# Four expert steps placed in half 0's PEER query blocks, and half of the first top lists placed in half 1

## What was changed

Half 0's PQ blocks 3 to 6 now take an expert step each, so slots, FOUR, FIRST_PE and WIDE move by eight. For that, the turn of h2 to rows (four groups of transposes and copies) comes ahead of the scores, the scores of the two token tiles get buffers of their own, and only the 16 lists of the first tile are made in the PQ blocks. The 16 lists of the second tile follow the dot products of groups 7 to 22, which are steps of half 1's first blocks (Q1 to XC). Routing 0 comes after the first two lists, routing 1 moves into the PQ blocks, and most others keep their block. The sub-key load moves from PQ block 0 to block 2 in half 0. New waits on the lists stand where half 1 writes over the scores.

```diff
-FOUR = ((152, 188),)
+FOUR = ((160, 196),)
-FIRST_PE = 206
+FIRST_PE = 214
-NUV0, NUV1, WIDE = 7, 17, 212
+NUV0, NUV1, WIDE = 7, 17, 220
-TICKS = [int(hf == 1 and (kind, i) not in NO_STEP) for hf, kind, i in SEQ]
+EARLY_STEPS = tuple((PQ, i) for i in (3, 4, 5, 6))
+TICKS = [int((kind, i) not in NO_STEP if hf else (kind, i) in EARLY_STEPS) for hf, kind, i in SEQ]
-ROUTE_TICK = {1: 0, 2: 1, 3: 7, 4: 12, 5: 13, 6: 15, 7: 50, 8: 58, 9: 66, 10: 69, 11: 71, 12: 74}
+ROUTE_TICK = {1: 2, 2: 8, 3: 11, 4: 16, 5: 17, 6: 19, 7: 51, 8: 58, 9: 66, 10: 73, 11: 75, 12: 78}
+LATE_LISTS = {7 + j: 16 + j for j in range(16)}
...
-        SCORES = rows_of(24, 2 * PH * TT, NK)
-        SUBT = rows_of(56, 16, NK)
+        SCORES = [[rows_of(24, 16, NK), rows_of(56, 16, NK)], [rows_of(24, 16, NK), rows_of(32, 16, NK)]]
+        SUBT = [rows_of(32, 16, NK), rows_of(56, 16, NK)]
...
# TensorE, PQ blocks
+                        if hf == 0 and m < 2:
+                            to_tokens(2 * m)
+                            to_tokens(2 * m + 1)
...
-                for g in range(8):
+                for g in range(0 if hf else 4, 8):
+                    to_tokens(g)
...
# ScalarE, attention(hf) and half(hf)
+                if hf:
+                    act.wait_ge(top_done, 5 * 32)
                 exps(0)
...
+                if hf:
+                    act.wait_ge(top_done, 5 * 16)
                 head_squares(hf, K1, NQK * hf + 8, K[hf], root=0)
...
# VectorE, expert steps
                         for j in LISTS_OF[g]:
                             top_list(1, j, 32 + j)
+                        if g in LATE_LISTS:
+                            top_list(0, LATE_LISTS[g], LATE_LISTS[g])
...
# VectorE, PQ blocks
-                    if hf == 0:
+                    if hf == 0 and m < 14:
                         dve.wait_ge(sc_done, m + 1)
-                        for tt in range(TT):
-                            top_list(0, 16 * tt + m, TT * m + tt)
+                        top_list(0, m, m)
...
-                    if (hf, m) == (0, 5):
-                        dve.wait_ge(top_done, 5 * 4)
+                    if (hf, m) == (0, 1):
                         routing(0)
                 if hf == 0:
-                    gate_weights(0)
-                    dve.wait_ge(top_done, 5 * 32)
-                    dve.wait_ge(tok_xpose, 4)
+                    tile_wait(dve, NO[0, PQ, 7], 1)
                     rms_scale(4, X[1], lambda k: col("norm1", k))
-                    dve.wait_ge(tok_copy, 10)
+                    for m in (14, 15):
+                        dve.wait_ge(sc_done, m + 1)
+                        top_list(0, m, m)
```

More of the change, by code:

```diff
@@ L514, in _ @@
                     sp.dma_start(kv_dram, flat(20, int((16 + E) * T))).then_inc(kv_stored, 16)
-                if (kind, i) == (PQ, 0):
+                if (hf, kind, i) in ((0, PQ, 2), (1, PQ, 0)):
+                    sp.wait_ge(kv_stored, 16)
                     sp.wait_ge(mix_ml, NML * (hf + 1))
-                    sp.dma_start(SUBT, a["sub_t"].rearrange("c (m n) -> c m n", n=NK)).then_inc(sub_loaded, 16)
+                    sp.dma_start(SUBT[hf], a["sub_t"].rearrange("c (m n) -> c m n", n=NK)).then_inc(sub_loaded, 16)
                 if (hf, kind, i) == (0, PQ, 3):
@@ L1037, in half @@
                     residual_blocks(WO2, 7, lambda k: mixed(hf, k), ready=mixed_ready, order=MIXED_ORDER)
-                pe.wait_ge(sub_loaded, 16 * (hf + 1))
+                if hf:
+                    pe.wait_ge(sub_loaded, 32)
                 def side_scores(m):
@@ L1043, in side_scores, with to_tokens @@
                         pe.wait_ge(sc_done, 16 * hf + m - 1)
+                    elif hf == 0:
+                        pe.wait_ge(tok_copy, 3 + m)
+                        pe.wait_ge(sub_loaded, 16)
                     for tt in range(TT):
                         mm = pe.matmul(PS[:, 4 + m % 2, tt * P:(tt + 1) * P], QUERY[:, m % 8, tt * P:(tt + 1) * P],
-                                       SUBT[:, m, :], start=True, stop=True, **LAX)
+                                       SUBT[hf][:, m, :], start=True, stop=True, **LAX)
                     mm.then_inc(sc_mm, 1)
[L1049 to L1061, removed]
-                if hf == 0:
-                    rms_sum(4, 6)
-                    rms_sum(4, 7)
-                pe.wait_ge(sc_done, 16 * (hf + 1))
-                for g in range(8):
+                def to_tokens(g):
                     src, tt, part = H if g < 4 else X[hf], g % 4 // 2, g % 2
@@ L1073, in half @@
                     mm.then_inc(tok_xpose, 1)
+                m = 0
+                for i in range(8):
+                    n = NO[hf, PQ, i]
+                    for t in weights_block(n, h, fresh=KT * (4 * hf + 3) if i == 0 else None, steps=False):
+                        if hf == 0 and m < 2:
+                            to_tokens(2 * m)
+                            to_tokens(2 * m + 1)
+                        if hf == 0 and m == 2:
+                            side_scores(0)
+                        if m >= (1 if hf else 2):
+                            side_scores(m - 1)
+                        if hf == 0 and 6 <= m < 14:
+                            rms_sum(4, m - 6)
+                        m += 1
+                        if t == 0:
+                            for _ in range(TICKS[n - 1]):
+                                next(experts_pe)
+                side_scores(15)
+                pe.wait_ge(sc_done, 16 * (hf + 1))
+                for g in range(0 if hf else 4, 8):
+                    to_tokens(g)
                 if hf == 0:
@@ L1543, in score_copy, with token_copy @@
                     act.wait_ge(sc_mm, 16 * hf + m + 1)
-                    act.activation(SCORES.rearrange("p (t m) n -> p t m n", m=16)[:, :, m, :],
-                                   PS[:, 4 + m % 2, 0:T].rearrange("p (t n) -> p t n", n=NK),
-                                   ACT.Copy).then_inc(sc_done, 1)
+                    for tt in range(TT):
+                        copied = act.activation(SCORES[hf][tt][:, m, :], PS[:, 4 + m % 2, tt * P:(tt + 1) * P], ACT.Copy)
+                    copied.then_inc(sc_done, 1)
+                def token_copy(g):
+                    act.wait_ge(tok_xpose, 10 * hf + g + 1)
+                    if g < 8:
+                        dst = (H2 if g < 4 else XSTAGE)[hf][:, g % 4 // 2, 512 * (g % 2):512 * (g % 2) + 512]
+                    else:
+                        dst = gate2[:, 512 * (g - 8):512 * (g - 8) + 512]
+                    act.activation(dst, PS[:, 4 + g % 2, :], ACT.Copy).then_inc(tok_copy, 1)
                 if hf == 0:
@@ L1555, in half @@
                     act.activation(QUERY[:, m % 8, :], out_tile(n, t), ACT.Copy).then_inc(evac_sem(n, t), 1)
-                    if m:
+                    if hf == 0 and m < 2:
+                        token_copy(2 * m)
+                        token_copy(2 * m + 1)
+                    if hf == 0 and m == 2:
+                        score_copy(0)
+                    if m >= (1 if hf else 2):
                         score_copy(m - 1)
-                    if hf == 0 and m >= 8:
-                        if m == 8:
+                    if hf == 0 and 4 <= m < 12:
+                        if m == 4:
                             act.wait_ge(x_loaded, 32)
-                        rms_square(4, X[1], m - 8)
+                        rms_square(4, X[1], m - 4)
                     if t:
@@ L1565, in half @@
                         settle()
-                    if (hf, m) == (0, 7):
+                    if (hf, m) == (0, 4):
                         gate_exps(0)
+                    if (hf, m) == (0, 14):
+                        ready_for_soft()
+                        rms_root(4)
                 score_copy(15)
[L1569 to L1578, removed]
+                for g in range(*((0, 8) if hf else (4, 10))):
+                    token_copy(g)
             act.wait_ge(par_loaded, 16)
@@ L1601, in top_list @@
             def top_list(hf, j, n):
-                sc = SCORES[:, j, :]
+                sc = SCORES[hf][j // 16][:, j % 16, :]
                 v8, i8 = TOPV[hf][:, 16 * j:16 * j + 16], TOPI[hf][:, 16 * j:16 * j + 16]
@@ L1617, in routing @@
                 lists_v, lists_i = TOPV[hf], TOPI[hf]
-                if hf:
-                    dve.wait_ge(top_done, 5 * (32 + 2 * it + 2))
+                dve.wait_ge(top_done, 5 * (32 * hf + 2 * it + 2))
                 if item:
@@ L1909, in half @@
                     dve.wait_ge(x_stored, 16)
+                    dve.wait_ge(tok_copy, 10)
                     dve.tensor_copy(UC[:, :, 0:2], ucarry[:, :, :]).then_inc(carried, 1)
@@ L2205, in half @@
                 for m in range(16):
-                    if hf == 0:
+                    if hf == 0 and m < 14:
                         dve.wait_ge(sc_done, m + 1)
-                        for tt in range(TT):
-                            top_list(0, 16 * tt + m, TT * m + tt)
```

(15 more changed lines are left out.)

## What the kernel has to compute

```
def peer(h, w_q, sub_keys, expert_u, expert_v):
    q = (h @ w_q)                            # 8 heads x 2 halves of 128
    scores = einsum('bshpc,hpnc->bshpn', q, sub_keys)      # 16 lists of 128 scores a token
    top_s, top_i = lax.top_k(scores, 16)                   # "top list"
    cand_s = top_s[..., 0, :, None] + top_s[..., 1, None, :]   # 16 x 16 sums a head
    best_s, best_pos = lax.top_k(cand_s, 16)               # "routing" of a head
    gate = softmax(best_s)
    ...
    act = gelu(einsum('td,tkd->tk', x, expert_u[idx]))     # "dot products"
    y = einsum('tk,tkd->td', gate * act, expert_v[idx])    # "accumulate"
x = x + gate2 * y
```

## Where the time went without the edit

| | |
|---|---|
| time, median of 3 runs | 2542.51 us (2541.02 to 2544.3) |
| span of the profiled execution | 2541.8 us |
| PE busy | 2091.1 us, 82% |
| VectorE (DVE) busy | 1749.3 us, 69% |
| ScalarE (ACT) busy | 677.4 us, 27% |
| DMA, mean | 314 GB/s, 798.33 MB |
| chain that ended last | PE 62%, DVE 18%, DMA 11%, issue 6% |

### One profiled run, no edit

The page is one execution under the profiler, slowest core; times in us unless marked ns, Lnnn a source line. Parts: engine busy times, 40 slices in busy tenths (PEclk is TensorE's granted clock), DMA queues, the critical chain, the costliest instruction groups (busy, mean ns, idle before and its releaser), DMA issues.

```text
span 2541.8 us, 26110 instructions
## 1 busy us (share of the span) xinstructions
PE 2091.1 (82%) x8858; PEld 1575.4 (62%) x8858; DVE 1749.3 (69%) x3682; ACT 677.4 (27%) x1578; POOL 779.6 (31%) x541
## 2 busy tenths in 40 slices
PE   8999999999999999999999989997555545354454
PEld 6887788887878888777888868885111212121121
DVE  5751230001437789787787978777999999999987
ACT  2104312102442422772231235532111111111110
POOL 0000000000001244444443422135646556455552
PEclk9999999999999999999999999998767777777777
DMA  6764454443246799999999987588999999999997
GB/s 267 276 261 134 141 195 150 149 151 131 100 152 233 274 385 401 361 377 377 412 421 421 414 317 277 201 330 342 422 421 422 421 421 422 421 396 421 422 421 301
DMA packets 115012, 798.33 MB, mean 314 GB/s; under 512 B 13344, under 2 KB 16544, under 8 KB 19520
## 3 DMA queue, kind: packets, MB, share of 16 engines
q0 software_dynamic: 74736, 540.57, 52.1%
q1 hardware_dynamic: 40144, 256.09, 27.1%
HBM read 790.27 MB, written 6.34 MB: 313 GB/s over the span
## 4 chain that ended last, share of the span: by engine, by line
PE 62%; DVE 18%; DMA 11%; issue 6%; ACT 2%; POOL 2%; DVEq 0%; SPq 0%; POOLq 0%; ACTq 0%
PE PS L637 48%; DMA reg<-in_expert_uv,experts 4%; DVE uv L1668 4%; PE PS L634 4%; DMA ring<-in_expert_uv,experts 4%; DVE acc L1697 3%; DVE reg L1668 2%; DMA uv<-in_expert_uv,experts 2%; PE PS L610 2%; DVE ring L1668 2%; PE PS L804 1%; POOL reg L583 1%; DMA out<-reg 1%; PE PS L808 1%; PE PS L794 1%
## 5 line engine op out<-in xcount | busy, mean ns | idle before, releaser
L637 PE MATMUL PS<-reg,ring 128*128 128x256 f32 x6016 | 1347.9, 383 | 28.1 <-ACT reg L1182 8.5
L637 PEld LDWEIGHTS PS<-reg,ring 128*128 128x128 f32 x6016 | 1142.9, 192 | 201.1 <-issue 42.3
L583 POOL DMA_INDIRECT uv<-in_expert_uv,experts x333 | 522.2, 1568 | 1533.7 <-DVE experts L1650 797.4
L1697 DVE SCALAR_TENSOR_TENSOR acc<-uv,coef,acc 128x1024 f32<-128x1024 f32 x267 | 343.0, 1285 | 9.5
L610 PE MATMUL PS<-uv,spare 128*128 128x512 f32 x252 | 163.6, 800 | 171.3 <-ACT spare L1109 166.0
L1668 DVE CUSTOM_DVE_ANT_0 uv<-uv,h_tok 128x1024 f32<-128x1024 f32 x226 | 267.4, 1219 | 22.2 <-DMA uv<-in_expert_uv,experts 22.1
L610 PE MATMUL PS<-reg,spare 128*128 128x512 f32 x212 | 141.8, 819 | 121.0 <-ACT spare L1109 115.7
L1120 ACT ACTIVATE acts<-dots 128x2 f32<-128x2 f32 (+2 forms) x185 | 37.6, 203 | 743.7 <-DVE dots L1668 743.6
L610 PEld LDWEIGHTS PS<-uv,spare 128*128 128x128 f32 x252 | 60.7, 255 | 273.7 <-issue 273.7
L610 PEld LDWEIGHTS PS<-reg,spare 128*128 128x128 f32 x212 | 52.1, 259 | 208.2 <-issue 208.2
L583 POOL DMA_INDIRECT reg<-in_expert_uv,experts x107 | 145.2, 1357 | 104.7 <-PE PS L610 62.2
(11 more groups left out here) (280 smaller groups left out, 2085.4 us busy)
## 6 DMA issues: line engine op xcount, KB each, us to landing
ring<-in_weights SPq DMA_DIRECT2D x228, 1024.0 KB
uv<-in_expert_uv,experts POOLq DMA_INDIRECT x333
kv_half<-reg SPq DMA_DIRECT2D x1, 2052.0 KB, 10.9
reg<-kv_half SPq DMA_DIRECT2D x1, 2052.0 KB, 16.8
reg<-in_sub_t SPq DMA_DIRECT2D x2, 1024.0 KB
x_tokens<-reg SPq DMA_DIRECT2D x2, 1024.0 KB, 4.2
reg<-in_expert_uv,experts POOLq DMA_INDIRECT x107, 24.9
uv<-x_tokens POOLq DMA_DIRECT2D x3, 512.0 KB
```

The lines of the kernel that those rows point to most:

```text
L583: gp.indirect_dma_start(UV[r], None, a["expert_uv_2"], bass.IndirectOffsetOnAxis(ap=experts[:, e % 256:e % 256 + 1], axis=0))\
L637: mm = pe.matmul(out_tile(n, t), w[:, t * P:(t + 1) * P], mv, start=first and k == order[0], stop=last and k == order[-1])
L1697: dve.scalar_tensor_tensor(acc[:, :], v, c, acc[:, :], ALU.mult, ALU.add).then_inc(acc_done, 1)
```

## On the chip

New time over old: 1.0067, so slower.

The changed kernel takes 2560.98 us (median of 4 runs, 2559.01 to 2562.23) against 2542.95 us before: a ratio of 1.0067, 95% interval 1.0054 to 1.0080, so 18 us slower. The profiled execution took 2558.7 us against 2541.8.

The account below looks back on a forecast made before the run. Bounds: TensorE's weight blocks, with VectorE liable to lag, then from 1757 us gathers on busy DMA engines. 2542.5 - 20.5 + 11 = 2533 us, range 2521 to 2546 with eight chances in ten.

Parts of the forecast that it names:

- The end: Last stretch, only gathers and sums of expert rows: eight slots fewer at 2.56 us each, 20.5 us gained.
- The lists: Half 1's blocks, about 870 to 965 us: 16 lists add 27 us to VectorE, 11 us lost in the sum.
- five lists: Half 1's blocks before 900 us: some five of the 16 moved lists fall where VectorE has room.
- one routing less there: Half 1's blocks: this and idle time after 980 us give back a few, so 13 us late becomes 11.
- The end of half 0: Half 0's PEER blocks: 16 lists leave VectorE, about as much expert work enters; no gain or loss, within 4 us.
- The strongest way to the slower side: Lag spreads into gathers, all 27 us of lists show, half 0's end waits on ScalarE: about 2551 us; slower 0.18.
- all 27 us of lists: Half 1: the 16 lists' whole VectorE time shows, as one part of the strongest way to the slower side.

## Review

### Why the prediction was wrong

2533 us was forecast, 2546 at most, faster by 10; the kernel takes 2561 us, slower by 18. The main cause is the 16 top lists, moved from half 0's last blocks into half 1's first, where VectorE has little room for them and TensorE waits for its results. With these lists left out and the four early expert steps kept, the kernel took 2540.1 us, 20.9 us less; with the lists moved and no early steps it took 2558.1 us, 15 us more than before. Between the start of half 1 and its attention the change loses 19.0 us; without the lists it loses none.

- **The end: right, and 2 us too much.** Eight slots fewer after the last weight block were to give 20.5 us. That stretch went from 789.6 to 771.4 us: 18.2 us came back, and about 19 in the other kernels that take the four expert steps in half 0. The Trainium skill says in "Perfetto Trace Analysis", under "Optimization Strategy", that where the limiting engine changes over a kernel, interleaving the regimes may help. The trace agrees for this half of the change.
- **The lists: right mechanism, too small a price.** That VectorE would hand TensorE's next input over late was forecast, and so it happened: the wait for the convolution's tiles grew from 1.0 to 10.3 us, and waits of 5.2 us on the scaling of the heads joined it. But the forecast was 11 us, and it is 19.0. Three things were wrong in the sum.
  - I let five lists vanish into VectorE's idle time ahead of 900 us. By the same block of the changed kernel (909 us) only three had begun, and the idle time up to there was 15.6 us, as against 15.8 before. The change had moved the room: two routings left half 1's first two steps, VectorE now waits in the first three for ScalarE's activation (8.9, 1.2 and 2.6 us), and the first list came only behind these. With the lists three steps earlier, three of them did cost nothing, but the stretch gained only about a microsecond: 13 others still stood ahead of the convolution's release. In the kernel with the lists moved and no early steps, where the two routings stayed in place, three lists did fill 4.8 us of that room, and the stretch from half 1's start to its attention lost 17.9 us all the same.
  - I took idle time for room one for one. From the first list's step to the release of the convolution, the lists gave VectorE 20.1 us more work than the same kernel without them has there, and its idle time fell only from 12.1 to 7.2 us. The rest, 15.2 us, made the stretch longer. And I gave credit for one routing less there. It had stood in the first step, where VectorE waited for 4.0 us right behind it, and with it put back there the stretch kept its 205.8 us.
  - I didn't count what a long wait does to TensorE. After 10.3 us of waiting its granted clock was 0.54 for 6.4 us, and the 16 matmuls in them cost about 3 us more than at full clock; where the wait was 1.0 us the clock stayed at 1.00. "TensorE: Matmul & The Clock Gate" in the Trainium skill, under "What's actually happening", tells of two clocks, 1.2 GHz when idle and 2.4 GHz when busy; the stretches at 0.54, near the lower, and at 1.00 fit these.
- **The end of half 0: wrong.** No loss was forecast, give or take 4 us; half 1 began 7.4 us later (9.1 less the 1.7 that stood there ahead of the change). I weighed VectorE's work that left against the work that came, and not the order in which it stands. Routing 1, 5.5 us long, came ahead of the fourth early step's dot products. Behind these waits ScalarE's activation, behind that a table load of 1.28 us and the last query copy, and TensorE waited 7.5 us for that copy. With routing 1 moved behind half 1's first step that wait was 1.9 us, half 1 began 6.5 us earlier (net of the start), and the kernel took 2554.5 us. The strongest way to the slower side named this wait for the fourth step's activation, beside all 27 us of lists showing, with 2551 us as its time. That wait came, and of the 27 us 19.0 showed; 2561 lies beyond that time, as routing 13, which stood in no sum, took about 5.6 us too.
- **Routing 13: not in the sum.** The place of this routing follows from slot numbers. Eight slots moved it from a query block, where it hid, into half 1's second output projection, ahead of an evacuation, and TensorE waited 4.0 us instead of 0.9 for what follows from that. With this routing alone put back the kernel took 2554.5 us, 6.4 less, and that wait was 0.9 us again.

In spans: +1.7 at the start (not the change's), +7.4 at the end of half 0, +19.0 to the attention, +7.0 from there to the last weight block, of which routing 13 makes about 5.6, and -18.2 at the end: 16.9 us. The forecast was -9.5, and the 26.4 us between them are 8.0 of the lists, 7.4 of half 0's end, 7.0 of the stretch behind the attention, 2.3 of the end and 1.7 of the start. So the lists are the largest cost, and their mis-sizing is under a third of the miss. What makes the remaining 1.4 us of the fourth term wasn't tried. In the traces of all the kernels with early steps TensorE waits 3.1 to 3.5 us, instead of 0.8, for VectorE's sum of squares at the end of half 1's feed-forward part; whether that is the reason isn't shown.

### What to carry to other kernels

Work that is taken out of a full stage is not gone: price it where it lands, by the order of instructions on the engine there and by the wait that ends last, not by busy time against idle time in a stretch. Idle time is room only if it lies behind the point where the new work may start and ahead of the release that counts; the rest is made of waits that stay as they are. When a schedule is shifted by a number of slots, go through everything that is placed by slot number, since a piece that hid may come to stand in front of a release.

### What the runs showed of the hardware that was not expected

TensorE ran at a granted clock of 0.54, near the lower of its two levels, for 6.4 us after standing still for 10.3 us on VectorE, and at 1.00 after that: a wait of 10 us cost about 13. One top list over 128 scores is eight VectorE instructions and 1.7 us, in half 1's blocks as before (the second MAX8 of a list takes 295 ns there, as it did in half 0), so it is not slower instructions that made the lists dear.
